# Even mixer: two Gelu polynomials from GpSimd to VectorE, and the recurrence's scans three attention pairs sooner

## The reference, cut to what the change touches

A two-layer decoder trunk, 512 tokens of width 1024. Layer 0 has the even mixer: sparse attention heads beside RG-LRU channel blocks, whose recurrence output is multiplied by a Gelu of a gate.

## Time and profile before

| what | value |
| --- | --- |
| time, median of 3 runs | 2146.66 us (2146.05 to 2146.78) |
| the profiled execution, time / span | 2147.75 us / 2146.0 us |
| TensorE busy | 2127.6 us (99%) |
| VectorE busy | 1678.9 us (78%) |
| ScalarE busy | 1197.8 us (56%) |
| GpSimd busy | 110.4 us (5%) |
| chain that ended last, shares | TensorE 86%, VectorE 8%, issue 2%, ScalarE 2%, GpSimd 1% |

### The profile page before, as it was taken

The page is one execution under the profiler, slowest core; times in us unless marked ns, Lnnn a source line. Parts: engine busy times, 40 slices in busy tenths (PEclk is TensorE's granted clock), DMA queues, the critical chain, the costliest instruction groups (busy, mean ns, idle before and its releaser), DMA issues.

```text
span 2146.0 us, 35597 instructions
## 1 busy us (share of the span) xinstructions
PE 2127.6 (99%) x12984; PEld 1881.8 (88%) x12984; DVE 1678.9 (78%) x2459; ACT 1197.8 (56%) x1943; POOL 110.4 (5%) x104
## 2 busy tenths in 40 slices
PE   9999999999999999999999999999999999999998
PEld 8999888775888899998899998898888888999987
DVE  8999986798565599999689999855366656999994
ACT  6555654476564565556465556455446546555662
POOL 0000000576000000000000000000000000000000
PEclk9999999999999999999999999999999999999999
DMA  4333432221352233333423333322323422333332
GB/s 150 106 107 111 143 111 72 79 72 57 130 174 79 79 98 99 107 117 114 153 69 108 107 118 127 126 83 92 107 78 119 156 74 76 108 100 105 126 110 98
DMA packets 74497, 227.78 MB, mean 106 GB/s; under 512 B 8177, under 2 KB 22641, under 8 KB 74402
## 3 DMA queue, kind: packets, MB, share of 16 engines
q1 hardware_dynamic: 69936, 214.98, 30.9%
q10 hardware_dynamic: 4466, 11.53, 1.6%
HBM read 224.39 MB, written 2.10 MB: 106 GB/s over the span
## 4 chain that ended last, share of the span: by engine, by line
PE 86%; DVE 8%; issue 2%; ACT 2%; POOL 1%; DMA 1%; DVEq 0%; ACTq 0%; POOLq 0%
PE ps L2444 12%; PE ps L2442 8%; PE ps L2440 8%; PE ps L2437 6%; PE ps L2488 6%; PE ps L2490 6%; PE ps L2489 6%; PE ps L527 6%; PE ps L528 6%; PE ps L529 6%; PE ps L2614 4%; PE ps L2615 4%; PE ps L2616 4%; DVE w_lo L450 2%; PE ps L2368 1%
## 5 line engine op out<-in xcount | busy, mean ns | idle before, releaser
L2442 PE MATMUL ps<-t_beside,w_hi 128*128 128x256 f32 x1280 | 362.5, 283 | 0.0
L2440 PE MATMUL ps<-t_beside,w_hi 128*128 128x256 f32 x1280 | 362.0, 283 | 0.3 <-ACT tmp L986 0.3
L2444 PE MATMUL ps<-t_beside,w_lo 128*128 128x256 f32 x1280 | 362.3, 283 | 0.0
L450 DVE TENSOR_TENSOR w_lo<-w_raw,w_hi 128x1024 fp32r<-128x1024 f32 x180 | 222.7, 1241 | 174.7 <-ACT w_hi L445 173.6
L445 ACT ACTIVATE w_hi<-w_raw 128x1024 fp32r<-128x1024 f32 x186 | 196.2, 1057 | 174.5 <-DMA w_raw<-in_wstream 124.2
L2444 PE MATMUL ps<-x_all,w_lo 128*128 128x256 f32 x960 | 270.3, 282 | 0.0
L527 PE MATMUL ps<-x_all,w_hi 128*128 128x256 f32 (+1 forms) x736 | 250.3, 340 | 1.1 <-POOL w_lo L745 0.5
L2440 PEld LDWEIGHTS ps<-t_beside,w_hi 128*128 128x128 f32 x1280 | 243.8, 190 | 8.2 <-ACT tmp L986 0.8
L528 PE MATMUL ps<-x_all,w_hi 128*128 128x256 f32 (+1 forms) x736 | 246.0, 334 | 0.0
L529 PE MATMUL ps<-x_all,w_lo 128*128 128x256 f32 (+1 forms) x736 | 245.7, 334 | 0.0
L2444 PEld LDWEIGHTS ps<-t_beside,w_lo 128*128 128x128 f32 x1280 | 244.3, 191 | 0.0
(11 more groups left out here) (392 smaller groups left out, 4715.4 us busy)
## 6 DMA issues: line engine op xcount, KB each, us to landing
w_raw<-in_wstream SPq DMA_DIRECT2D x286, 512.0 KB, 3.5
w_raw_odd<-in_wstream SPq DMA_DIRECT2D x80, 512.0 KB, 3.5
x_raw<-in_wstream SPq DMA_DIRECT2D x28, 512.0 KB, 5.7
gain_bc<-in_wstream SPq DMA_DIRECT2D x8, 512.0 KB, 7.0
tmp<-in_post_gains ACTq DMA_DIRECT2D x8, 512.0 KB, 3.7
gain_bc<-in_gains ACTq DMA_DIRECT2D x7, 512.0 KB, 4.4
h<-in_x SPq DMA_DIRECT2D x4, 512.0 KB, 5.7
c_mem<-in_mem ACTq DMA_DIRECT2D x2, 1024.0 KB, 5.1
```

What stands on the lines that cost most here:

```text
L450: nc.vector.tensor_tensor(wl, raw(v), wh.bitcast(f32), ALU.subtract).then_inc(w_ready, 1)
L2440: nc.tensor.matmul(left, wh[:, at], both[:, b, 0, :], start=first, stop=False, skip_group_check=True)
L2442: nc.tensor.matmul(left, wh[:, at], both[:, b, 1, :], start=False, stop=False, skip_group_check=True)
L2444: last = nc.tensor.matmul(left, wl[:, at], both[:, b, 0, :], start=False, stop=final, skip_group_check=True)
```

```diff
         TANH_AT = (5, 6, 9, 11)
+        POLY_AT = (4, 5)
+        SCAN_AT = (6, 7, 8, 9)
         GELU_AT = (6, 7, 10, 12)
...
                 def poly(c):
                     G, Z = e_gate[:, c, :], e_t[:, c % 2, :]
                     pool.wait_ge(p_free, PT0[i, "gate"] + c + 3)
-                    if c >= 2:
-                        pool.wait_ge(e["gelu"], c - 1)
+                    pool.wait_ge(e["poly"], c)
+                    pool.wait_ge(e["gelu"], c - 1)
                     link(nc.gpsimd.tensor_tensor(Z, G, G, ALU.mult))
                     link(nc.gpsimd.tensor_scalar(Z, Z, 0.044715, 1.0, ALU.mult, ALU.add))
                     nc.gpsimd.tensor_tensor(Z, Z, G, ALU.mult).then_inc(e["poly"], 1)
 
-                poly(0)
-                poly(1)
                 for c in range(LRUT):
...
+                def poly(c):
+                    G, Z = e_gate[:, c, :], e_t[:, c % 2, :]
+                    dve.wait_ge(p_free, PT0[i, "gate"] + c + 3)
+                    if c < 2:
+                        dve.wait_ge(e["bv"], c + 3)
+                    else:
+                        dve.wait_ge(e["gelu"], c - 1)
+                    link(nc.vector.scalar_tensor_tensor(Z, G, 0.044715, G, ALU.mult, ALU.mult))
+                    nc.vector.scalar_tensor_tensor(Z, Z, 1.0, G, ALU.add, ALU.mult).then_inc(e["poly"], 1)
...
-                    if m in (9, 10, 11, 12):
-                        scan(m - 9)
+                    if m in POLY_AT:
+                        poly(POLY_AT.index(m))
+                    if m in SCAN_AT:
+                        scan(SCAN_AT.index(m))
                     if m in GELU_AT:
                         gelu(GELU_AT.index(m))
```

## The result

The changed kernel takes 2150.44 us (median of 19 runs, 2149.26 to 2152.64), the kernel before 2146.71 us (median of 19, one of which took 6188 us). The ratio is 1.0016, 95% interval 1.001 to 1.0022: slower by 3.7 us by the medians. The profiled execution took 2151.17 us beside a span of 2149.3 us.

The account below looks back on a forecast made before the run. TensorE sets the pace, held up by VectorE's queue: 7.1 + 4.7 us added, less 0.8 + 3.1 idle and 2.5 won back, some 5.3; less 1.2, about 4 us slower. Forecast 2150.2 us, likely 2146.6 to 2154.0.

Parts of the forecast that it names:

- a gain over 0.2%: Whole kernel: TensorE's waits on the attention loop's other engines, some 4 us, bound the win; chance 0.03.
- VectorE's operations would be slowed beside GpSimd: VectorE in the attention loop: a scan takes 2.30 us beside GpSimd and 1.21 after, a polynomial operation 1.77.
- VectorE would be some 5.3 us late at pair 10: VectorE up to pair 10: added operations, less filled idle time and time won back, leave some 5.3 us.
- The four polynomial operations: VectorE, pairs 4 and 5: four added operations at 1.77 us each, 7.1 us in all.
- the scans of pairs 6, 7 and 8 together: VectorE, pairs 6 to 8: scans moved there add 2.3 + 1.2 + 1.2 = 4.7 us.
- idle time shrank: VectorE up to pair 10: idle time of 0.8 + 3.1 us is filled by the added work.
- came back in operations that ran unslowed: VectorE, pairs 7 to 9: GpSimd is done sooner, so a Gelu product, scan and scaling give back about 2.5 us.
- TensorE would follow VectorE: Pairs 6 to 9: reciprocals queue behind VectorE's added work; the transposes wait for them, and TensorE with them.
- some 1.2 us would then come back: From pair 10: VectorE is lighter, but only TensorE's short remaining waits vanish, about 1.2 us.
- The strongest way to a faster kernel: Polynomials mostly fit VectorE's idle time nearly unslowed, and lighter pairs 10 to 12 remove TensorE's waits: 2144.5 us.
- the prediction's own sum of about 4 us: Whole kernel: some 5.3 us of VectorE delay, less about 1.2 us of vanished TensorE waits, net about 4 us slower.

## Why the prediction was right

The kernel became slower by 3.7 us (2146.71 to 2150.44), because the scans were put into pairs 6 and 7 of the attention loop, where VectorE's operations are slowed beside GpSimd's work and where VectorE has no idle time once TensorE's scores have come. With the scans moved alone the kernel took 2150.68 us against 2147.26 before, the loss in full; with the polynomials moved alone 2147.61 us, no loss that can be measured. Each pair opens on VectorE with the reciprocal that scales the probabilities of the pair before, which TensorE then transposes; from one reciprocal to the next VectorE needs 6.05 and 5.44 us in pairs 6 and 7 of the changed kernel. TensorE, which went from one pair's transposes to the next in 3.8 and 3.6 us there before, waits for the reciprocals (through ScalarE's scaling), up to 2.5 us at a time.

Point by point:

- The prediction held a gain over 0.2% for very unlikely, since TensorE's waits around the attention loop came to some 4 us. No run contradicts it: the largest gain was 2.4 us, of the kernel before with GpSimd's products cut to one column (which leaves the recurrence's inputs out). The 4 us are a low count, as waits inside a row of transposes are not listed.
- That VectorE's operations would be slowed beside GpSimd held: a scan took 2.30 us in pair 6, 1.63 us in pair 7 and 1.21 us in pair 8, where GpSimd stood idle; polynomial operations took 1.08 to 1.76 us, and 0.68 to 0.70 us with GpSimd's products cut to one column. The Trainium skill, in SBUF — State Buffer, section Who interferes with whom, says that a VectorE instruction with two SBUF inputs contends with a GpSimd instruction that reads SBUF. The trace agrees, on the other side too: the masked minimum over 384 columns, which reads one input from PSUM, took 0.54 us beside GpSimd (at 517.8 us of the kernel before) and 0.55 us without it (at 527.1 us). The scalings, which read one tensor, were slowed as well: two of 128x512 took 1.78 us beside GpSimd (at 516.1 us of the kernel before) and 0.88 us without it (at 526.3 us).
- The prediction added up that VectorE would be some 5.3 us late at pair 10. It held, and nearly term by term. The reciprocal that opens pair 10 came at 521.55 us instead of 515.93, 5.3 us later once the 0.3 us by which the profiles differ are taken off. The four polynomial operations took 6.2 us (7.1 forecast), the scans of pairs 6, 7 and 8 together 5.1 us (4.7), idle time shrank by 3.5 us (3.9), and 2.5 us came back in operations that ran unslowed (2.5).
- That TensorE would follow VectorE held. In the changed kernel and in all six variants the transposes of pair 9 begin 0.72 to 0.75 us after the reciprocal that opens pair 10 (1.24 us in the kernel before, where the scaling between them was slowed). That some 1.2 us would then come back held roughly: TensorE was 4.8 us late at pair 9 and 3.2 us at pair 13.
- What the sum left open is which of the two moves makes the loss, as it put both into one queue. By the runs the polynomials alone make VectorE 0.2 us late at pair 10: 3.6 of their 6.2 us fill idle time, and 2.4 us come back because GpSimd is done sooner. The scans alone make it 5.2 us late: 4.1 us more work up to there, and 1.2 us of waiting for a product. The largest idle time, 3.1 us, lies ahead of the masked minimum of pair 6, which waits for TensorE's scores. The polynomials stand ahead of it and fill it; the scans stand behind it and cannot.
- The strongest way to a faster kernel was said to be that the polynomials fit into idle time and run nearly unslowed. 3.6 of their 6.2 us did fill idle time, but they were slowed, and the scans decided. With GpSimd's products cut to one column the changed kernel was at 0.9991 of the kernel before, and the kernel before, cut in the same way, at 0.9988: the change then costs some 0.6 us, which is inside the intervals.
- Not foreseen was the clock. After its waits TensorE ran at 1.2 instead of 2.4 GHz twice, over 3 us each, and its busy time rose by 2.9 us while its listed waits hardly grew. With matmuls that compute nothing of use put into the waits the clock stayed up, and the kernel still took 2150.11 us. So in most of that time TensorE would have waited for VectorE anyhow, and the clock makes some 0.6 to 0.9 us of the loss.
- That the forecast of 2150.2 us came within 0.3 us is in part luck: it stood some 0.5 us below the prediction's own sum of about 4 us, for no stated reason, and it had no term for the clock.

## What to carry to other kernels

Cost a move of work into a pipelined loop iteration by iteration: compare the moved-to engine's time from one hand-over to the next with what the pacing engine has to do in that iteration, and use the durations of the operations beside whatever else runs there, not their mean. Idle time counts only where the moved work can reach it: 6.2 us put ahead of an engine's waits were free, in part because they let another engine finish sooner, and scans put behind those waits cost 3.4 us. When freeing one engine starts its next work sooner, look at which operations of the neighbour that work will now lie beside.

## What the runs showed of the hardware

TensorE's granted clock fell to 0.5 after waits of 1.4 to 2.9 us in a loop that was otherwise busy: twice in the changed kernel (from about 503.7 and 513.9 us, after waits of 1.37 and 2.48 us), twice with the scans moved alone (after 2.86 and 1.51 us) and once with the polynomials moved alone (after 1.37 us). It did not fall after every such wait: the same 1.37 us with the scans in pairs 8 to 11, 1.47 us in the change without GpSimd's products and 1.44 us in the kernel before were followed by a clock of 1.0. What decides is not shown. The first fall in the changed kernel cost little, because TensorE still waited 0.40 us for ScalarE's scaled probabilities at the end of it; in the second the scores of one pair took 2.08 us instead of 1.13.
